# Two-layer hybrid decoder: seven of nine first projection chunks computed as three products of rounded parts

## What was changed

Chunks 0 and 1 stay as they are. For chunks 2 to 8 ScalarE copies h and each weight chunk to fp32r tiles, VectorE writes h - high to another tile and w - high over the weight chunk in the ring itself (a second name of the ring in fp32r). TensorE then runs 24 fp32r matmuls for a chunk in place of eight f32 ones. The tiles for the high parts are those of the merge and of the feed-forward, and one more of 128 x 1024. In layer 0 the work on the memory tokens and the rope tables comes later in the order of ScalarE and VectorE.

```diff
+N_WHOLE = 2
+N_SPLIT = 9 - N_WHOLE
...
-        ring = sb("ring", [P, RING, SLAB])
+        with ExitStack() as shared:
+            ring = shared.enter_context(nc.sbuf_tensor("ring", [P, RING, SLAB], F32))
+        ring_low = sb("ring_low", [P, RING, SLAB], F32R)
...
             gu_w = sb_split("gate_up_w", [P, 2, 2, 2 * OCT])
+            last_w = sb_split("last_chunk_w", [P, OCT])
...
@@ TensorE
-                        m = fm_chunk(l, ch, bank(b or 6)[:, (ch % 2) * 256:(ch % 2) * 256 + 256])
+                        o = bank(b or 6)[:, (ch % 2) * 256:(ch % 2) * 256 + 256]
+                        m = fm_chunk(l, ch, o) if ch < N_WHOLE else fm_parts(l, ch, o)
                     m.then_inc(proj_done, 1)
+
+            def fm_parts(l, ch, o):
+                slab(FIRST_SLAB[l] + ch // 3)
+                at, cols = chunk_at(l, ch)
+                w = chunk_high(ch), ring_low[:, at, cols]
+                if ch == N_WHOLE:
+                    pe.wait_ge(proj_h_split, l + 1)
+                pe.wait_ge(chunk_split, N_SPLIT * l + ch - N_WHOLE + 1)
+                for kc in range(KC):
+                    for a, c in ((0, 0), (0, 1), (1, 0)):
+                        m = mm(o, w[a][:, kc * P:(kc + 1) * P], h_split_part(c)[:, kc, :],
+                               kc == 0 and (a, c) == (0, 0), kc == KC - 1 and a == 1)
...
@@ ScalarE
             def project(l):
-                if l == 0:
-                    ... squares and roots of the memory tokens
+                act.wait_ge(h_ready, KC * (3 * l + 1))
+                act.copy(h_split_part(0), hT[:, :, :]).then_inc(proj_h_high, 1)
+
+                def chunk_to_high(ch):
+                    n = FIRST_SLAB[l] + ch // 3
+                    act.wait_ge(landed[n % RING], 16 * (n // RING + 1))
+                    at, cols = chunk_at(l, ch)
+                    act.copy(chunk_high(ch), ring[:, at, cols]).then_inc(chunk_split_high, 1)
+
+                for ch in range(N_WHOLE, 6):
+                    chunk_to_high(ch)
                 for b in (1, 3, 5, 4):
+                    if b == 3:
+                        for ch in range(6, 9):
+                            chunk_to_high(ch)
+                        if l == 0:
+                            ... squares and roots of the memory tokens
                     act.wait_ge(proj_done, 6 * l + PROJECT_ORDER.index(b) + 1)
...
@@ VectorE
             def project(l):
+                dve.wait_ge(proj_h_high, l + 1)
+                dve.wait_ge(h_ready, KC * (3 * l + 1))
+                tt_(h_split_part(1), hT[:, :, :], h_split_part(0), ALU.subtract).then_inc(proj_h_split, 1)
+
+                def chunk_to_low(ch):
+                    dve.wait_ge(chunk_split_high, N_SPLIT * l + ch - N_WHOLE + 1)
+                    at, cols = chunk_at(l, ch)
+                    tt_(ring_low[:, at, cols], ring[:, at, cols], chunk_high(ch), ALU.subtract).then_inc(chunk_split, 1)
+
+                for ch in range(N_WHOLE, 6):
+                    chunk_to_low(ch)
+                copy_projected(0)
+                for ch in range(6, 9):
+                    chunk_to_low(ch)
                 if l == 0:
                     ... scaling of the memory tokens
+                copy_projected(2)
+                if l == 0:
                     dve.wait_ge(con_loaded, 32)
                     rope_tables()
```

More of the change, by code:

```diff
@@ L378, in inv_count, with h_split_part, chunk_high, chunk_at @@
             return INV_DVE * l + 2 + 6 * j + 2 * step + g
+        def h_split_part(part):
+            return down_w[:, part, :, :].rearrange("p b (k t) -> p (b k) t", t=SEQ)
+        def chunk_high(ch):
+            k = ch - N_WHOLE + 1
+            if ch == 8:
+                return last_w[:, :]
+            return gu_w[:, k // 4, (k // 2) % 2, (k % 2) * OCT:(k % 2 + 1) * OCT]
+        def chunk_at(l, ch):
+            return (FIRST_SLAB[l] + ch // 3) % RING, slice((ch % 3) * OCT, (ch % 3 + 1) * OCT)
         def octet_part(n, part):
@@ L406, in trunk @@
         h_ready = sem("h_ready")
+        proj_h_high = sem("proj_input_high")
+        proj_h_split = sem("proj_input_split")
+        chunk_split_high = sem("proj_weights_high")
+        chunk_split = sem("proj_weights_split")
         proj_done = sem("proj_done")
@@ L657, in project @@
                     for ch in ((2 * b, 2 * b + 1) if b < 4 else (8,)):
-                        m = fm_chunk(l, ch, bank(b or 6)[:, (ch % 2) * 256:(ch % 2) * 256 + 256])
+                        o = bank(b or 6)[:, (ch % 2) * 256:(ch % 2) * 256 + 256]
+                        m = fm_chunk(l, ch, o) if ch < N_WHOLE else fm_parts(l, ch, o)
                     m.then_inc(proj_done, 1)
+            def fm_parts(l, ch, o):
[9 more added lines that the diff above has]
+                               kc == 0 and (a, c) == (0, 0), kc == KC - 1 and a == 1)
+                        if kc == 0:
+                            first(m)
+                return m
             def fm_chunk(l, ch, o):
@@ L1446, in project @@
             def project(l):
-                if l == 0:
[L1448 to L1453, removed]
-                for b in (1, 3, 5, 4):
+                act.wait_ge(h_ready, KC * (3 * l + 1))
[7 more added lines that the diff above has]
+                    chunk_to_high(ch)
+                for b in (1, 3, 5, 4):
+                    if b == 3:
+                        for ch in range(6, 9):
+                            chunk_to_high(ch)
+                        if l == 0:
+                            act.wait_ge(mem_loaded, 16)
+                            for tt in range(TT):
+                                act.activation(mem_n[:, tt, :], mem_sb[:, tt, :], ACT.Square,
+                                               accum_out=stat[:, 2 + tt:3 + tt]).then_inc(mem_squares, 1)
+                            for tt in range(TT):
+                                root(stat[:, 2 + tt:3 + tt])
                     act.wait_ge(proj_done, 6 * l + PROJECT_ORDER.index(b) + 1)
@@ L1793, in project, with copy_projected @@
             def project(l):
+                dve.wait_ge(proj_h_high, l + 1)
[5 more added lines that the diff above has]
+                    tt_(ring_low[:, at, cols], ring[:, at, cols], chunk_high(ch), ALU.subtract).then_inc(chunk_split, 1)
+                def copy_projected(b):
+                    dve.wait_ge(proj_done, 6 * l + PROJECT_ORDER.index(b) + 1)
+                    dve.tensor_copy(pfm[:, 2 * b:2 * b + 2, :].rearrange("p a b -> p (a b)"), bank(b or 6))\
+                       .then_inc(proj_dve, 1)
+                for ch in range(N_WHOLE, 6):
[3 more added lines that the diff above has]
+                    chunk_to_low(ch)
                 if l == 0:
@@ L1800, in project @@
                            .then_inc(mem_scaled, 1)
-                    dve.wait_ge(h_ready, KC)
+                copy_projected(2)
+                if l == 0:
                     dve.wait_ge(con_loaded, 32)
                     rope_tables()
[L1804 to L1807, removed]
                 dve.wait_ge(proj_dve, 2 * (l + 1))
```

## The computation

```python
h = rms_norm(x, norm_mix[l])                  # (256, 1024) f32
p = h @ w_in[l]                               # the combined input projection, f32
pA, pB, pC, pD = split(p)                     # nsa, pool, rwkv, gla
...
x = x + sum_i(sigmoid(h @ Wg[i] + bg[i]) * (o[i] @ Wb[i])) @ W_out
x = x + cross_attention(rms_norm(x, norm_ca[l]), rms_norm(mem, mem_norm))
x = x + (swiglu if l == 0 else moe_swiglu)(rms_norm(x, norm_ffn[l]))
```

## Where the time went without the edit

| | |
|---|---|
| median of three executions | 1750.99 us |
| the profiled execution, its own time | 1747.82 us |
| its span in the profile | 1746.0 us |
| mean granted clock of TensorE | 0.981 |
| TensorE matmuls busy | 1650.6 us (95%) |
| VectorE busy | 588.3 us (34%) |
| ScalarE busy | 446.5 us (26%) |
| chain that ended last | PE 85%, DVE 6%, DMA 5%, ACT 3%, issue 1% |
| layer 1 projection, 608 to 640 us: PE, DVE, ACT busy | 31.67, 5.14, 2.49 us |

### Its profile

The page is one execution under the profiler, slowest core; times in us unless marked ns, Lnnn a source line. Parts: engine busy times, 40 slices in busy tenths (PEclk is TensorE's granted clock), DMA queues, the critical chain, the costliest instruction groups (busy, mean ns, idle before and its releaser), DMA issues.

```text
span 1746.0 us, 31155 instructions
## 1 busy us (share of the span) xinstructions
PE 1650.6 (95%) x14012; PEld 1183.9 (68%) x14012; DVE 588.3 (34%) x999; ACT 446.5 (26%) x766; POOL 0.2 (0%) x4
## 2 busy tenths in 40 slices
PE   7999999998999898999999879999999999999997
PEld 6577877876999876778788655555555555555553
DVE  2634336525555326233384131212121112122212
ACT  2401333435333312023243322111111121112112
POOL 0000000000000000000000000000000000000000
PEclk9999999998999999999999979999999999999999
DMA  8213323432555322232234549999999899989991
GB/s 340 109 38 114 139 90 147 150 140 109 192 199 189 145 108 74 73 144 98 85 145 147 215 146 418 416 385 355 411 416 401 339 413 416 416 334 413 417 417 72
DMA packets 60950, 409.29 MB, mean 234 GB/s; under 512 B 4368, under 2 KB 4752, under 8 KB 27920
## 3 DMA queue, kind: packets, MB, share of 16 engines
q1 hardware_dynamic: 60528, 405.94, 59.0%
q10 hardware_dynamic: 288, 1.31, 0.2%
HBM read 406.19 MB, written 1.05 MB: 233 GB/s over the span
## 4 chain that ended last, share of the span: by engine, by line
PE 85%; DVE 6%; DMA 5%; ACT 3%; issue 1%; SPq 0%; DVEq 0%; ACTq 0%
PE ps L601 81%; PE ps L622 3%; DMA pairs_last<-stream 2%; DMA ring<-stream 2%; DVE arena L1745 2%; DVE arena L1742 1%; DVE arena L2130 0%; DVE x L1745 0%; ACT arena L1422 0%; DVE arena L1787 0%; ACT arena L1484 0%; DMA par<-params 0%; DVE gate_up_w L1745 0%; ACT arena L1510 0%; DVE arena L2072 0%
## 5 line engine op out<-in xcount | busy, mean ns | idle before, releaser
L601 PE MATMUL ps<-ring,arena 128*32 128x128 f32 (+3 forms) x3504 | 329.4, 371 | 7.9 <-DMA ring<-stream 5.8
L1745 DVE TENSOR_TENSOR arena<-arena,ps 128x512 f32<-128x512 f32 (+3 forms) x190 | 110.8, 583 | 670.2 <-ACT arena L1703 525.2
L601 PE MATMUL ps<-hT,ring 128*128 128x256 f32 x1216 | 279.2, 386 | 2.9 <-ACT arena L1484 2.7
L601 PEld LDWEIGHTS ps<-ring,arena 128*32 128x32 f32 (+1 forms) x3504 | 172.3, 124 | 131.6 <-issue 72.4
L601 PEld LDWEIGHTS ps<-hT,ring 128*128 128x128 f32 x1216 | 230.5, 193 | 41.6 <-ACT arena L1484 7.9
L601 PE MATMUL ps<-h_parts,gate_up_w 128*128 128x256 f32 x1440 | 176.5, 281 | 6.2 <-DVE gate_up_w L1745 5.0
L601 PEld LDWEIGHTS ps<-h_parts,gate_up_w 128*128 128x128 f32 x1440 | 173.5, 188 | 10.6 <-issue 6.3
L601 PE MATMUL ps<-arena 64*64 64x64 f32 (+10 forms) x2160 | 160.3, 261 | 15.3 <-issue 4.7
L601 PE MATMUL ps<-pairs_first,arena 128*64 128x256 f32 (+3 forms) x1744 | 157.4, 369 | 1.1 <-DMA pairs_first<-stream 1.1
L601 PEld LDWEIGHTS ps<-arena 64*64 64x64 f32 (+4 forms) x2160 | 127.2, 151 | 42.8 <-issue 19.4
L601 PE MATMUL ps<-pairs_last,arena 128*64 128x256 f32 (+3 forms) x1600 | 151.7, 374 | 4.5 <-DMA pairs_last<-stream 3.8
(11 more groups left out here) (248 smaller groups left out, 1178.1 us busy)
## 6 DMA issues: line engine op xcount, KB each, us to landing
ring<-stream SPq DMA_DIRECT2D x78, 1536.0 KB, 6.2
ring<-stream SPq DMA_DIRECT2D x44, 2048.0 KB, 15.5
pairs_last<-stream SPq DMA_DIRECT2D x22, 2048.0 KB, 15.5
pairs_first<-stream SPq DMA_DIRECT2D x22, 2048.0 KB, 15.0
ring<-stream SPq DMA_DIRECT2D x44, 1024.0 KB, 11.2
pairs_last<-stream SPq DMA_DIRECT2D x22, 1024.0 KB, 10.7
pairs_first<-stream SPq DMA_DIRECT2D x22, 1024.0 KB, 11.3
con<-consts SPq DMA_DIRECT2D x1, 2175.0 KB, 22.0
```

Source lines behind the costliest of these rows:

```text
L601: return pe.matmul(o, a, b, start=start, stop=stop, skip_group_check=True)
L1745: return dve.tensor_tensor(o, a, b, op)
```

## Expected

TensorE was taken to set the time where the change acts: 8.9 us saved, less 0.8 for the starts and 0.5 for the RWKV chain, some 7.6 us, giving 1743.4 us with a range of 1738 to 1749.5 us.

## Timing with the edit

The edit hardly moved the run time (-0.41%).

The changed kernel took 1745.41 us (median of 18 executions, 1740.93 to 1754.05) against 1754.24 us for the kernel before, run beside it (18 executions, 1747.60 to 1762.34). The ratio is 0.9959, with a 95% interval of 0.9940 to 0.9977. The quotient of the two medians, 0.9950, lies inside that interval. On the first median of 1750.99 us the ratio is 7.2 us less, between 4.0 and 10.5 us.

What follows compares the result with a forecast made beforehand.

Steps and rivals of the forecast that it cites:

- 0.63 us for each of 14 chunks: Projections of both layers, chunks 2 to 8: three fp32r products save TensorE 0.63 us a chunk, 8.9 us for both layers.
- The price of a product: Projection on TensorE: an f32 chunk costs 3.45 us, three products 2.82 us, the latter read from the feed-forward's rows.
- The splitting is hidden: Start of chunk 2: split ready near 614.4 us, TensorE ending chunk 1 about 614.5; later splits run ahead.
- the prediction's 0 to 0.7: Start of chunk 2 in each layer: TensorE waits 0 to 0.7 us for the split; 0.8 us deducted for both starts.
- The term for the RWKV chain: Behind the projection: about 0.5 us taken off for steps of the RWKV chain that wait for VectorE.
- The memory work: Layer 0: memory work starts later but ends near 36 us, before TensorE ends the projection near 41 us.
- the 8.9 us without deductions: Both layers' projections: TensorE's whole saving of 8.9 us, before taking off anything for starts or the RWKV chain.
- the two deductions: Taken off the 8.9 us saved: 0.8 us for the starts of both layers and 0.5 us for the RWKV chain.
- the 0.5 us for the chain: RWKV chain behind the projection: about 0.5 us lost in steps that wait for VectorE.
- the 0.4 us for the start in layer 1: Layer 1, start of chunk 2: its share of the 0.8 us deducted for TensorE waiting on the first split.

## Review

### Why the prediction was right, and what in it was mis-sized

**The cause.** The kernel got 0.41% faster (ratio 0.9959, 0.9940 to 0.9977) because TensorE sets the time in this stage and three fp32r products of a 128 x 1024 chunk take it 2.83 us where the f32 product took 3.45. The prediction said this, with 0.63 us for each of 14 chunks. What showed it to be the cause: with every split and the new order of the memory work kept, but f32 products, the time was that of the kernel before (ratio 1.0013, 0.9986 to 1.0040; at equal clock +0.3 +- 0.9 us). With the three products run twice the kernel took 31.7 us more than before, and with one of the three left out 21.4 us less, both at equal clock (every execution brought to the same mean granted clock by a fitted 1.6 us for each 0.001). The changed kernel is 8.2 us under the kernel before in this reading, so the two are 39.9 us above it and 13.2 us below it, where the products added and left out are worth 39.5 us and 13.2 us. TensorE's time in this step reaches the end one to one in both directions.

**The price of a product.** The Trainium skill states ("FP8 and Floating Point Precision", section "TensorE Precision Notes") that true FP32 makes 4 passes through the array, high and low parts in all combinations. Three explicit products are those passes without low x low. The trace agrees in part: the three are cheaper than the f32 product, though not by a quarter. An estimate with that page would be three quarters of 3.45 us, 2.59 us; measured were 2.83 us, so a separate fp32r matmul costs somewhat more than a quarter of an f32 one (118 against 108 ns). The measured price was already in the feed-forward's rows (2.82 us), and the prediction rightly took it from there.

**The splitting is hidden.** The prediction put the first low weight part 0.1 us before TensorE needs it and took off 0.4 us a layer. In layer 1 the low part was ready at about 616.3 us and TensorE began chunk 2 at 616.40 without idle time. So this term should have been about zero there. It is a narrow margin. In layer 0 TensorE waited 0.3 us when the split chunks were multiplied in f32, 0.8 us when the three products were run twice, and not at all in the changed kernel's profile, where the two whole chunks took longer (21.99 - 14.02 = 7.97 us, against 7.21 us in the run that waited 0.3 us). So in layer 0 the wait was 0 to 0.8 us by execution, close to the prediction's 0 to 0.7.

**The term for the RWKV chain was wrong.** The prediction took off 0.5 us for steps that wait for VectorE. The lead of TensorE in layer 0 was 3.17 us right behind the projection and still 3.17 us 37 us later, and in layer 1 2.37 us at both places. VectorE begins this chain when chunks 6-7 are copied, and it began 2.54 us earlier in layer 0 (40.03 against 42.57 us), less than TensorE's lead; no longer wait of TensorE came of it. With the product of low weights and high input left out, VectorE began the chain only 3.56 us earlier than in the changed kernel, as it ended the rope tables after its input was there, and still the chain's first product was 7.64 us earlier, as much as the fill before it. VectorE has that much slack here, so the deduction should have been zero.

**The memory work.** It was expected to end near 36 us, before TensorE ends the projection near 41 us. VectorE scaled the last memory tile from 35.16 to 35.91 us, and TensorE ended the projection at 41.97 us.

**The sum.** 7.6 us were forecast; 7.2 us is the ratio's, 7.96 us the sum of the two stages in the traces, 8.2 +- 0.8 us the difference at equal clock. The measured times cannot tell 7.6 us from the 8.9 us without deductions, as both lie inside 8.2 +- 0.8 and inside 4.0 to 10.5. So the closeness of the total says nothing for the two deductions, and that 7.6 came so near is in part luck: the 0.5 us for the chain and the 0.4 us for the start in layer 1 were not found. What the traces lack of 8.9 us is in layer 0: 3.60 us gained there against 4.36 in layer 1. In this profile that is no wait for the split. A view of layer 0 between 14.5 and 15.5 us (line, op, count, busy us, mean ns), before and then after, shows it:

```profile
L601 PE MATMUL ps<-hT,ring 128*128 128x256 f32 x6 | 1.7, 430 | 0.0
```

```profile
L622 PE MATMUL ps<-hT,ring 128*128 128x256 f32 x4 | 1.9, 634 | 0.0
```

In that execution of the changed kernel the same f32 matmuls of the unchanged chunks 0 and 1 took 634 ns for longer before they fell to 379 ns. In layer 1 of the kernel before, between 607 and 608 us, the granted clock is 0.50 (third figure from the end of the second row) and these matmuls take 634 ns too:

```profile
L601 PE MATMUL ps<-hT,ring 128*128 128x256 f32 x3 | 1.5, 634 | 0.0
607.00:608.00 1.00, 1.00 (x4) 0.82 (x4) 0.00 (x0) 1.00 (x5) 0.00 (x0) 0.50 0.00 0
```

So 634 ns is read as the lower clock level and 379 ns as the higher; for the stretch of layer 0 the profile's own clock column reads 1.00, so there the durations are the evidence and not the column. The Trainium skill ("TensorE: Matmul & The Clock Gate", section "What's actually happening") says that the same kernel can have a different number of cold matmuls from run to run. That agrees with these rows, and with one product less layer 0 gained 7.26 us over this execution and layer 1 only 6.63, so most of the missing 0.76 us was back in a kernel with the same splits.

### What to carry to other kernels

Where TensorE is the busy engine and two others idle, an f32 product can be traded for three products of rounded parts, and the gain is the difference of the two prices per chunk, read from rows of each kind in the same kernel (3.45 against 2.83 us here). Leave as many chunks whole at the start as cover the split of the input and of the first weights (two chunks here: 0.1 us to spare in layer 1, and in layer 0 up to 0.8 us too few), and place the copies of finished banks so that they do not hold up the splits. Judge a change of half a per cent by the stage, between two marks on the bound engine, and by executions at equal clock, with a look at whether the change moves the clock itself: the spans of the two profiles differed by 0.6 us where the stages differed by 7.96.

### What the runs showed of the hardware that was not expected

The mean granted clock of the kernel before, on the same work, differed from 0.972 to 0.981 between executions, and the times follow it nearly without scatter: 1.6 us for each 0.001 over all kernels, with a scatter of 1.2 us left (standard deviation) where the times of one kernel ranged over 13 to 15 us. The stretches at the lower level come at different places in each execution. These are busy times by stretch (us, PE, PEld, DVE, ACT, POOL, granted clock, DMA share, GB/s), before and then after:

```profile
100.00:200.00 100.00, 95.47 (x854) 77.25 (x851) 35.39 (x89) 18.32 (x38) 0.00 (x0) 1.00 0.30 111
...
300.00:340.00 40.00, 35.69 (x242) 33.16 (x241) 27.30 (x38) 14.78 (x25) 0.00 (x0) 0.96 0.38 142
```

```profile
100.00:200.00 100.00, 95.54 (x749) 75.90 (x744) 31.39 (x82) 17.84 (x38) 0.00 (x0) 0.95 0.30 111
...
300.00:340.00 40.00, 35.70 (x249) 33.38 (x249) 28.55 (x39) 14.79 (x25) 0.00 (x0) 1.00 0.43 157
```

The engine was as busy in both (95.5 us of 100), and the clock fell in one and not in the other. This is where the lead of 3.17 us went. Two pairs of the same products in layer 0, before and then after:

```profile
111.61 5.43 PE L601 MATMUL ps<-ring,hT 128*128 128x384 f32 x16
...
153.24 3.62 PE L601 MATMUL ps<-hT,ring 128*128 128x256 f32 x16
```

```profile
108.43 7.12 PE L622 MATMUL ps<-ring,hT 128*128 128x384 f32 x16
...
154.71 3.62 PE L622 MATMUL ps<-hT,ring 128*128 128x256 f32 x16
```

The first still begins 3.18 us earlier in the changed kernel, but takes 7.12 us in place of 5.43; the second begins 1.47 us later. Whether the change has a part in this is open. Between 100 and 200 us the profiles of the three altered kernels (f32 products, one product less, three products twice) have granted clocks of 0.95, 0.95 and 0.97, as the changed kernel has 0.95, and only the one profile of the kernel before has 1.00. Between 300 and 340 us the clock fell in the kernel before and in the first two of those (0.96 each), and not in the changed kernel. With one profile of each kernel this is too little to tell an effect of the change from chance, and what decides where such a drop falls was not tested.
